# Gate and up matmuls over the high and low halves of the activations side by side, in one core's feed-forward stages

## What was changed

`xhi` and `xlo` of an activation tile now lie side by side, as `x_both[:, k, 0, :]` and `x_both[:, k, 1, :]`. For each of the 8 k of a gate or up tile, one matmul of 512 columns multiplies the high part of the weights with both, into the two halves of a bank, and one of 256 columns adds the low part of the weights times `xhi` to the left half. Gate tile j has bank 4 + j and up tile j has bank 6 + j, each bank being one tile's two halves. ACT copies the right half to SBUF and DVE adds the left one: two more ACT copies and two more DVE additions of 128x256 for each hidden tile j than before (the up operand of the product is now in SBUF). The order on PE is gate 0, up 0, gate 1, up 1, down. So the gate chunk's slot comes free after gate 1, and on ACT and DVE the whole work on the hidden tiles of a pair now stands ahead of the rounding and splitting of the next three chunks. Before the third feed-forward stage, PE waits for the last rotary step (which uses bank 6), and at the ends of the stages one chunk is split later.

```diff
@@ -164,8 +164,9 @@
             whi = parts.enter_context(nc.sbuf_tensor("whi", [P, SPLIT, CH], F32R))
             wlo = parts.enter_context(nc.sbuf_tensor("wlo", [P, SPLIT, CH], F32R))
         odd_expert = sb("odd_expert", [P, RAW, CH])
-        xhi = [sb(f"x{i}hi", [P, KT, TOK], F32R) for i in range(2)]
-        xlo = [sb(f"x{i}lo", [P, KT, TOK], F32R) for i in range(2)]
+        x_both = [sb(f"x{i}", [P, KT, 2, TOK], F32R) for i in range(2)]
+        xhi = [x[:, :, 0, :] for x in x_both]
+        xlo = [x[:, :, 1, :] for x in x_both]
         h = sb("h", [P, TT, D])
         xn = sb("xn", [P, TT, D])
         arena = sb("arena", [P, 9728])
@@ -279,8 +280,9 @@
         h_ready = sem("h_ready")
         outer_half = sem("outer_half")
         ffn_half, h_tile = sem("ffn_half"), sem("h_tile")
-        gu0_done, silu_ready, prod_ready, hhi_ready, hlo_ready = [sem(n) for n in (
-            "gu0_done", "silu_ready", "prod_ready", "hhi_ready", "hlo_ready")]
+        gate0_done, up0_done, gate_part, up_part, gsum_ready, usum_ready, silu_ready, prod_ready, hhi_ready, hlo_ready = [sem(n) for n in (
+            "gate0_done", "up0_done", "gate_part", "up_part", "gsum_ready", "usum_ready", "silu_ready", "prod_ready",
+            "hhi_ready", "hlo_ready")]
         sig_ready, conv_ready, csum_done, cmu_ready, cent_ready, csq_ready, cms_ready, crt_ready, cn_ready, \
             csilu_ready, chi_ready, clo_ready = [sem(n) for n in (
                 "sig_ready", "conv_ready", "csum_done", "cmu_ready", "cent_ready", "csq_ready", "cms_ready",
@@ -994,25 +996,27 @@
                 for bank in range(4):
                     pe.matmul(ps[bank][:, :], zeros[:, 0:P], zeros[:, :], start=True, stop=False, skip_group_check=True)
 
-                def gate_or_up(slot, col, last_first):
-                    hi = whi[:, slot, :].rearrange("p (k n) -> p k n", k=KT)
-                    lo = wlo[:, slot, :].rearrange("p (k n) -> p k n", k=KT)
-                    for j in range(2):
-                        for k in range(KT):
-                            x_part(k, col == 0 and j == 0)
-                            mm = split_product(ps[4 + j][:, col:col + TOK], hi[:, k, j * P:j * P + P],
-                                               lo[:, k, j * P:j * P + P], xhi[x][:, k, :], xlo[x][:, k, :],
-                                               k == 0, k == KT - 1)
-                        if j == 0 and last_first:
-                            mm.then_inc(gu0_done, 1)
-                    mm.then_inc(chunk_used, 1)
+                def gate_or_up(slot, j, bank, fresh):
+
+                    hi = whi[:, slot, :].rearrange("p (k n) -> p k n", k=KT)[:, :, j * P:j * P + P]
+                    lo = wlo[:, slot, :].rearrange("p (k n) -> p k n", k=KT)[:, :, j * P:j * P + P]
+                    for k in range(KT):
+                        x_part(k, fresh)
+                        pe.matmul(bank[:, :], hi[:, k, :], x_both[x][:, k, :, :].rearrange("p b n -> p (b n)"),
+                                  start=k == 0, stop=False, skip_group_check=True)
+                        mm = pe.matmul(bank[:, 0:TOK], lo[:, k, :], xhi[x][:, k, :], start=False, stop=k == KT - 1,
+                                       skip_group_check=True)
+                    return mm
 
                 def pair(i, phase, last):
                     cb = s + 3 * i
+                    gate, up = phase % SPLIT, (phase + 1) % SPLIT
                     pe.wait_ge(lo_ready, cb + 1)
-                    gate_or_up(phase % SPLIT, 0, False)
+                    gate_or_up(gate, 0, ps[4], True).then_inc(gate0_done, 1)
                     pe.wait_ge(lo_ready, cb + 2)
-                    gate_or_up((phase + 1) % SPLIT, TOK, True)
+                    gate_or_up(up, 0, ps[6], False).then_inc(up0_done, 1)
+                    gate_or_up(gate, 1, ps[5], False).then_inc(chunk_used, 1)
+                    gate_or_up(up, 1, ps[7], False).then_inc(chunk_used, 1)
                     pe.wait_ge(lo_ready, cb + 3)
                     slot = (phase + 2) % SPLIT
                     hi = whi[:, slot, :].rearrange("p (k n) -> p k n", k=2)
@@ -1095,6 +1099,7 @@
             rotate(kb_t[:, 4:6, :], hs + 3)
             linear_rows(c0 + 5, 1)
             pe.wait_ge(evac_a, evac_count[c0 + 5][1])
+            pe.wait_ge(rope_done, 3)
             swiglu(2, 0)
             keep_busy(16, ps[7])
             turn(xn, (xn_ready, 20))
@@ -1408,31 +1413,37 @@
             round_to(moe_at + 2)
 
             def swiglu(q):
-                s, b = ffn_starts[q], PAIRS * q
+                s = ffn_starts[q]
                 warm(ACT.Silu)
                 round_to(s + 3)
 
-                def silus(i, cb):
-                    act.wait_ge(gu0_done, i + (b + 1))
-                    act.activation(f_silu[:, 0, :], ps[4][:, 0:TOK], ACT.Silu).then_inc(silu_ready, 1)
-                    act.wait_ge(chunk_used, cb + 2)
-                    act.activation(f_silu[:, 1, :], ps[5][:, 0:TOK], ACT.Silu).then_inc(silu_ready, 1)
+                def gate_and_up(i):
+
+                    for j in range(2):
+                        if j == 0:
+                            act.wait_ge(gate0_done, i + (PAIRS * q + 1))
+                        else:
+                            act.wait_ge(chunk_used, 3 * i + (s + 1))
+                        act.activation(f_silu[:, j, :], ps[4 + j][:, TOK:2 * TOK], ACT.Copy).then_inc(gate_part, 1)
+                        act.wait_ge(gsum_ready, 2 * i + (FT * q + j + 1))
+                        act.activation(f_silu[:, j, :], f_silu[:, j, :], ACT.Silu).then_inc(silu_ready, 1)
+                        if j == 0:
+                            act.wait_ge(up0_done, i + (PAIRS * q + 1))
+                        else:
+                            act.wait_ge(chunk_used, 3 * i + (s + 2))
+                        act.activation(f_prod[:, j, :], ps[6 + j][:, TOK:2 * TOK], ACT.Copy).then_inc(up_part, 1)
 
                 with act.Fori(0, PAIRS // 2) as it:
                     for half in range(2):
-                        i, cb = 2 * it + half, 6 * it + (s + 3 * half)
+                        gate_and_up(2 * it + half)
                         for j in range(3):
                             c0_ = s + 3 * half + 3 + j
                             act.wait_ge(raw_in[c0_ % RAW], 16 * it + landed(c0_))
                             act.wait_ge(chunk_used, 6 * it + (c0_ - SPLIT + 1))
                             act.activation(whi[:, c0_ % SPLIT, :], raw[:, c0_ % RAW, :], ACT.Copy).then_inc(hi_ready, 1)
-                            if j == 0:
-                                silus(i, cb)
                 n["chunk"] = s + 3 * PAIRS
-                cb = s + 3 * (PAIRS - 1)
-                round_to(cb + 4)
-                silus(PAIRS - 1, cb)
-                round_to(cb + 5)
+                gate_and_up(PAIRS - 1)
+                round_to(s + 3 * PAIRS + 2)
 
 
             row_stats(h, ((h_tile, 1), (h_ready, 3)))
@@ -2000,31 +2011,41 @@
                 s, b = ffn_starts[q], FT * q
                 split_to(s + 3)
 
+                def gate_sum(i, j):
+
+                    dve.wait_ge(gate_part, 2 * i + (b + j + 1))
+                    dve.tensor_tensor(f_silu[:, j, :], f_silu[:, j, :], ps[4 + j][:, 0:TOK], ALU.add).then_inc(gsum_ready, 1)
+
                 def hidden_tile(i, j):
+
+                    dve.wait_ge(up_part, 2 * i + (b + j + 1))
+                    dve.tensor_tensor(f_prod[:, j, :], f_prod[:, j, :], ps[6 + j][:, 0:TOK], ALU.add).then_inc(usum_ready, 1)
+                    dve.wait_ge(usum_ready, 2 * i + (b + j + 1))
                     dve.wait_ge(silu_ready, 2 * i + (b + j + 1))
-                    dve.tensor_tensor(f_prod[:, j, :], f_silu[:, j, :], ps[4 + j][:, TOK:2 * TOK], ALU.mult).then_inc(prod_ready, 1)
+                    dve.tensor_tensor(f_prod[:, j, :], f_prod[:, j, :], f_silu[:, j, :], ALU.mult).then_inc(prod_ready, 1)
                     dve.wait_ge(prod_ready, 2 * i + (b + j + 1))
                     dve.tensor_copy(hh_hi[:, j, :], f_prod[:, j, :]).then_inc(hhi_ready, 1)
                     dve.wait_ge(hhi_ready, 2 * i + (b + j + 1))
                     dve.tensor_tensor(hh_lo[:, j, :], f_prod[:, j, :], hh_hi[:, j, :].bitcast(F32),
                                       ALU.subtract).then_inc(hlo_ready, 1)
 
+                def hidden(i):
+
+                    for j in range(2):
+                        gate_sum(i, j)
+                        hidden_tile(i, j)
+
                 with dve.Fori(0, PAIRS // 2) as it:
                     for half in range(2):
+                        hidden(2 * it + half)
                         for j in range(3):
                             c0_ = s + 3 * half + 3 + j
                             dve.wait_ge(hi_ready, 6 * it + (c0_ + 1))
                             dve.tensor_tensor(wlo[:, c0_ % SPLIT, :], raw[:, c0_ % RAW, :],
```

(11 more changed lines are left out.)

## The computation

```python
def swiglu(x, w_gate, w_up, w_down):
    return (jax.nn.silu(x @ w_gate) * (x @ w_up)) @ w_down

def second_block(...):
    for layer in range(DEPTH_2):
        if layer == N_A_LAYERS:
            shared_kv = shared_moba_kv(h, positions, kv_norm_g, w_kv, k_norm_g)
        h = h + 0.5 * swiglu(rms_norm_2(h, ffn1_norm_g[layer]), ffn1_w_gate[layer],
                             ffn1_w_up[layer], ffn1_w_down[layer])
        ...
        h = h + 0.5 * swiglu(rms_norm_2(h, ffn2_norm_g[layer]), ffn2_w_gate[layer],
                             ffn2_w_up[layer], ffn2_w_down[layer])
    return h
```

## Where the time went without the edit

| | before |
|---|---|
| time, median of 3 runs | 1904.69 us |
| profiled execution, its own time | 1901.49 us |
| its span in the profile | 1899.5 us |
| PE busy | 1738.8 us (92%) |
| DVE busy | 900.0 us (47%) |
| ACT busy | 643.9 us (34%) |
| mean granted TensorE clock | 0.973 |
| PE's share of the chain that ended last | 73% |

### Profiler output for the unedited kernel

How to read it: one execution, slowest core, us unless ns; L and a number is a source line. 1 busy time by engine, 2 the same in 40 slices (tenths; PEclk the granted TensorE clock), 3 DMA queues, 4 the chain that set the end, 5 groups by cost and what they waited for, 6 DMA issues and landing times.

```text
span 1899.5 us, 33310 instructions
## 1 busy us (share of the span) xinstructions
PE 1738.8 (92%) x14137; PEld 1453.3 (77%) x14137; DVE 900.0 (47%) x1395; ACT 643.9 (34%) x859; POOL 43.9 (2%) x53
## 2 busy tenths in 40 slices
PE   6998988978888888899999989999899999899998
PEld 6986877545555455499999869999789997469998
DVE  4775464110111101255557765555755557745554
ACT  4444452101111111243434154334433334443332
POOL 2000000000000000000000400000000000000000
PEclk9999989999998999999999999999999999999999
DMA  9643326999999999855554124555355553015560
GB/s 298 190 149 129 111 93 260 416 417 418 418 418 418 418 417 417 303 177 177 186 190 143 35 89 155 194 181 180 108 174 180 188 187 131 25 67 177 182 193 23
DMA packets 191145, 409.99 MB, mean 216 GB/s; under 512 B 6887, under 2 KB 141182, under 8 KB 174700
## 3 DMA queue, kind: packets, MB, share of 16 engines
q1 hardware_dynamic: 189104, 404.55, 58.8%
q0 software_dynamic: 1744, 4.53, 0.8%
q10 hardware_dynamic: 236, 0.06, 0.0%
HBM read 408.06 MB, written 1.05 MB: 215 GB/s over the span
## 4 chain that ended last, share of the span: by engine, by line
PE 73%; DMA 10%; DVE 8%; ACT 5%; SPq 3%; issue 1%; POOL 0%; ACTq 0%; DVEq 0%; POOLq 0%
PE bank L525 18%; PE bank L526 17%; PE bank L527 17%; DMA odd_expert<-in_w_up_dram 9%; PE bank L813 4%; PE bank L856 3%; PE bank L826 3%; SPq L412 3%; DVE wlo L1543 2%; PE bank L987 2%; PE bank L845 2%; PE bank L641 1%; ACT whi L1153 1%; PE bank L667 1%; DVE prob L1801 1%; ACT xn L1175 1%
## 5 line engine op out<-in xcount | busy, mean ns | idle before, releaser
L2017 DVE TENSOR_TENSOR wlo<-raw,whi 128x2048 fp32r<-128x2048 f32 x120 | 275.1, 2292 | 273.2 <-ACT whi L1428 273.2
L1428 ACT ACTIVATE whi<-raw 128x2048 fp32r<-128x2048 f32 x120 | 229.7, 1914 | 277.8 <-PE bank L527 277.8
L525 PE MATMUL bank<-x1hi,whi 128*128 128x256 f32 x976 | 279.2, 286 | 4.9 <-DVE x1lo L1575 4.2
L527 PE MATMUL bank<-x1lo,whi 128*128 128x256 f32 x976 | 276.1, 283 | 0.0
L526 PE MATMUL bank<-x1hi,wlo 128*128 128x256 f32 x976 | 276.1, 283 | 0.0
L525 PE MATMUL bank<-x0hi,whi 128*128 128x256 f32 x880 | 249.5, 284 | 1.7 <-DVE x0lo L1575 1.7
L526 PE MATMUL bank<-x0hi,wlo 128*128 128x256 f32 x880 | 249.0, 283 | 0.0
L527 PE MATMUL bank<-x0lo,whi 128*128 128x256 f32 x880 | 249.0, 283 | 0.0
L1543 DVE TENSOR_TENSOR wlo<-raw,whi 128x2048 fp32r<-128x2048 f32 x71 | 162.0, 2289 | 89.9 <-ACT whi L1153 89.5
L525 PEld LDWEIGHTS bank<-x1hi,whi 128*128 128x128 f32 x976 | 187.0, 192 | 8.8 <-issue 7.7
L526 PEld LDWEIGHTS bank<-x1hi,wlo 128*128 128x128 f32 x976 | 187.1, 192 | 1.6 <-issue 0.7
(11 more groups left out here) (293 smaller groups left out, 2465.0 us busy)
## 6 DMA issues: line engine op xcount, KB each, us to landing
raw<-in_ffn_w_gate_dram SPq DMA_DIRECT2D x44, 1024.0 KB, 5.4
raw<-in_ffn_w_up_dram SPq DMA_DIRECT2D x44, 1024.0 KB, 5.3
raw<-in_ffn_w_down_dram SPq DMA_DIRECT2D x44, 1024.0 KB, 4.9
raw<-in_w_gate_dram SPq DMA_DIRECT2D x32, 1024.0 KB, 18.2
raw<-in_w_up_dram SPq DMA_DIRECT2D x32, 1024.0 KB, 21.5
raw<-in_w_down_dram SPq DMA_DIRECT2D x32, 1024.0 KB, 20.9
odd_expert<-in_w_gate_dram SPq DMA_DIRECT2D x32, 1024.0 KB, 22.3
odd_expert<-in_w_up_dram SPq DMA_DIRECT2D x32, 1024.0 KB, 22.7
```

Source lines behind the costliest of these rows:

```text
L525: pe.matmul(dst, a_hi, b_hi, start=first, stop=False, skip_group_check=True)
L527: return pe.matmul(dst, a_hi, b_lo, start=False, stop=last, skip_group_check=True)
L1428: act.activation(whi[:, c0_ % SPLIT, :], raw[:, c0_ % RAW, :], ACT.Copy).then_inc(hi_ready, 1)
L2017: dve.tensor_tensor(wlo[:, c0_ % SPLIT, :], raw[:, c0_ % RAW, :], whi[:, c0_ % SPLIT, :].bitcast(F32), ALU.subtract).then_inc(lo_ready, 1)
```

## Timing with the edit

Change in run time: -0.28%.

| | before | after |
|---|---|---|
| time, median | 1904.61 us (9 runs, 1903.7 to 1905.8) | 1900.13 us (9 runs, 1895.9 to 1901.14) |
| ratio to before, 95% interval | | 0.9972 (0.9962 to 0.9982) |
| profiled execution, its own time | 1901.49 us | 1897.2 us |
| its span | 1899.5 us | 1895.2 us |

What follows compares the result with a forecast made beforehand. The prediction took TensorE to bound the feed-forward stages: -17.6 us from wider matmuls plus 3.5 us lost at the edges gave -14 us, or 1890.5 us, range 1882 to 1902.

Steps and rivals of the forecast that it cites:

- What bounds the stages: Feed-forward stages: TensorE sets the pace, busy for all 100 us of a 100 us window at full granted clock.
- The cost of a triple: Gate and up matmuls: three of 256 columns, 0.360 us, become one of 512 plus one of 256, 0.3475 us; -17.6 us over 1408.
- the 16.6 us forecast: Feed-forward loop: a pair was to go from 17.0 to 16.6 us.
- The work added on ACT and DVE hides: Feed-forward loop: added ACT and DVE operations must hide under the down product (5.46 us); no stall expected.
- The forecast slack: Feed-forward loop: second hidden tile ready 0.4 us before PE needs it, next gate chunk's split 0.5 us before.
- The edges: Starts and ends of feed-forward stages: some gain lost to a late up chunk and the rotary wait, +3.5 us in the sum.
- the up chunk that the first stage wants one tile earlier: First feed-forward stage: up chunk, split behind the activations, is wanted one tile earlier, costing about 2 us.
- the wait for the last rotary step: At the edges of the feed-forward stages: waiting for the last rotary step costs 1 to 2 us.
- The sum: Whole kernel: -17.6 us from the matmuls plus 3.5 us at the edges gives -14 us, or 1890.5 us.

## Afterwards

### Why the prediction was wrong in size

**What bounds the stages: right.** The prediction said that TensorE's own pace sets the time of the feed-forward loop. After the change PE was busy for 100.00 of 100 us in the same window, at the full granted clock.

**The cost of a triple: this step failed.** Three matmuls of 256 columns (narrow), 3 x 0.120 = 0.360 us, were to become one of 512 (wide) and one narrow at the distances that each has in a series of its own width, 0.2275 + 0.120 = 0.3475 us, which over 1408 triples is 17.6 us. Measured in the changed kernel: 0.3528 us. From a wide matmul to the narrow one behind it there are 0.236 us, and from that to the next wide one 0.117 us. That gives back 5.3 of the 12.5 ns, 7.5 us in all. The down product, in which every matmul is wide, also begins a little slower behind such a mixed stretch (24 matmuls in 5.50 instead of 5.47 us), 1.5 us in all. So a pair (four gate and up tiles, then the down product of two) went from 16.98 to 16.79 us, 8.4 us over 44 pairs, and not the 17.6 us forecast.

**The main cause, shown.** Wide and narrow matmuls take turns, and the turns cost about half of what the wide ones save. With the same matmuls in another order, eight wide and then eight narrow in each tile, the pair took 16.61 us, which is the 16.6 us forecast, and the kernel 1894.07 us, 6.1 us below the changed kernel. That is 8 us gained by the pairs and 2 lost where a stage starts and the wide matmuls wait for their activations. With all 32 wide ones of a pair in a row they stood 0.227 us apart, so neither the side-by-side activations nor the width is slow by itself. The Trainium skill, in "TensorE: Matmul & The Clock Gate", section "Back-to-back issue gap", puts the isolated distance, that of a single matmul and not of a stream, at N/2.4 + 2.5 ns: 109.2 ns for 256 columns and 215.8 ns for 512. The traces have 120 and 227 ns in series of one width and 117 and 236 ns in turns, and they decide. An estimate from the page's figures has a triple save 2 x 109.2 - 215.8 = 2.6 ns; the series of this case have 12.5 ns, and it saved 7.

**The work added on ACT and DVE hides: right.** Two more copies and two more additions for each hidden tile cost no time in the loop. With the wide matmul taken apart into two of 256 columns and that work left in, a pair took 16.98 us, as before the change. The forecast slack was 0.4 us for the second hidden tile and 0.5 us for the next gate chunk; the trace shows 0.5 and 0.8. A slip of addition is in the second: rounding done at 2.5 us and a split of 2.29 us make 4.8 us, not 4.9, and a slack of 0.7. How much it needs the cover of PE's own work was seen when all narrow matmuls were put at the end of a pair: the first hidden tile came 0.6 us too late in each pair and the kernel took 1924.33 us, 24 us more than the changed one.

**The edges: near in their sum, not in their parts.** Forecast were 3.5 us: 2 for the up chunk that the first stage wants one tile earlier, 1 to 2 for the wait for the last rotary step. The kernel with the wide matmuls taken apart was 3.0 us above the kernel before (1907.94 against 1904.97, interval 0.8 to 4.4). In the changed kernel the up chunk cost 1.2 us (gate and up of the first stage's first pair against the others of its loop: 1.40 us more, 0.18 before). The wait for the last rotary step, for which the prediction gave no row, cost nothing: from the last matmul of the stage ahead of it to the first one of the third feed-forward stage it is 1.66 us before (1385.45 to 1387.11) and 1.66 us after (1383.92 to 1385.58). So only 1.2 of the 3.5 us are found where they were forecast, and that the sum came near 3.0 is luck. The rest lies within what the code outside the feed-forward stages varies by from one execution to the next (1.7 us in one stretch of that kernel's profile went with a granted clock of 0.66 in 5 us of it, against 1.00 there before and after the change), and was not resolved.

**The sum.** Forecast -17.6 + 3.5 = -14 us. Measured by parts: -8.4 (pairs) + 3.0 (edges) = -5.4, against 4.5 us measured. The range (1882 to 1902 us) held the time, the direction was right, and the size was three times too large, because a small difference of two rates was taken from two series of one width each and carried over to a mixed one.

What stays open is why TensorE loses time at the turns. The traces exclude the granted clock (1.00 throughout the loop), the activations' layout, the work of the other engines and the change between high and low weights (the down product changes between them in series of 512 columns at 0.227 us). They do show that a wide matmul's distance depends on how long its series has run. In the kernel before, behind narrow matmuls, the first five distances of the down product are 0.233, 0.236, 0.228, 0.233 and 0.231 us, and then 0.227. In turns every wide one stands at 0.236, in groups of eight at 0.230, in the groups of 32 at 0.227. Why a series starts slower was not tried.

### What to carry to other kernels

When matmuls are merged into wider ones, read the distances from a stretch that has the mix and the order of the new code; where there is none, take the two series as the best case, and order the new code so that matmuls of one width stand together. Group them only as far as the dependent engines still have work to hide behind: against turns of one and one, groups of eight gained 6 us here, groups of 32 lost 24 us. Look at the starts of the stages too, where a longer group wants its operands sooner. A kernel that does the new work in the old widths tells the price of the added work and of the edges in one run.

### What the hardware showed beyond that

The start of a wide series depends on what PE did ahead of it. In the down product of the changed kernel, behind the turns, the first 12 matmuls of 512 columns stand 0.232 us apart and the last 12 0.227 us, with nothing waiting; before the change, behind narrow matmuls alone, it was 0.229 and 0.227 us, and with groups of eight again 0.229 and 0.227. It is not peculiar to turns: with all narrow matmuls at the end of a pair, where PE stood before the down product, the first distance is 0.335 us, and the eight after it lie between 0.224 and 0.236.

The same code outside the feed-forward stages does not take the same time in each execution. The stretch up to the first feed-forward stage, whose instructions the change leaves as they are, ended at 811.5, 812.8, 816.4, 815.3 and 813.4 us in the five profiled executions. And in the attention stretch ahead of the last feed-forward stage the execution of after was 1.6 us longer (100.08 against 98.47 us), with a granted clock of 0.92 and 0.91 in two windows of 10 us in which the one of before had 1.00:

```profile
1606.30:1616.30 10.00, 7.64 (x28) 3.16 (x27) 8.51 (x15) 4.83 (x9) 0.00 (x0) 0.92 0.34 106
1616.30:1626.30 10.00, 8.44 (x31) 3.59 (x31) 7.68 (x11) 3.74 (x5) 0.00 (x0) 0.91 0.00 0
```

In the window before them PE was busy for 8.60 of 10 us, and in the first of the two for 7.64, as in the windows of before at the same place (8.65 and 7.64); with the wide matmuls taken apart, and with groups of eight, the same stretch took 98.26 and 98.47 us. A difference of 1 to 2 us there between two traces is therefore no effect of the change.
